# Attention in groups of four key blocks and head pairs, with keys and V on TensorE tiles

## What was changed

The attention is unrolled in Python: 164 items, each one pair of heads times up to four key blocks of one query tile. Per item TensorE forms two scores, 64 rows of queries as weights and up to 512 keys moving, on two row tiles (one per head); two heads' V are 64-column weights on two column tiles and the transposed attention weights move past them, so that the output is accumulated transposed and turned back once a turn, after a copy to SBUF by ScalarE. One scan per head covers up to 512 keys and starts from the last product of the group before it; a 1 is fed in on the diagonal, in place of the mask. Scores, sigmoids, weights and their transposes in SBUF have two buffers per head of the pair; the sigmoid's buffer is also the buffer of the weights. ScalarE copies three quarters of the transposes, VectorE one quarter. To make room, the masks of the DeltaNet stage are freed before the attention, and one gain is loaded at the start of the output projection. Cut to its core:

```diff
-    HS = H // 2
     PAIRS = g.QKT // 2
-    NEW_BLOCK, PAST_BLOCK = g.TILES, g.TILES + 1
+    PAST_BLOCK, NEW_BLOCK = g.TILES, g.TILES + 1
     SCALE = float(DD) ** -0.5
-    MASKED = -1e30
+    WIDEST = 4
+    HALF = WIDEST * P
+    ONE_PAST = 2 * HALF
...
+    def groups(turn):
+
+        if turn == 0:
+            return [(PAST_BLOCK, 2)]
+        out, end = [], turn
+        while end > 0:
+            out.append((max(end - WIDEST, 0), min(end, WIDEST)))
+            end -= WIDEST
+        return out
+
+    TURNS = g.T17
+    items = [(turn, gi, j, first, blocks) for turn in range(TURNS) for gi, (first, blocks) in enumerate(groups(turn)) for j in range(PAIRS)]
+    N = len(items)
...
+    def on_dve(i, e):
+
+        return e == 0 and i % 2 == 1
+
...
+        fresh = g.sb("a_fresh", [P, HALF + P], at=life)
+        two = lambda name: [[g.sb(f"a_{name}{b}{e}", [P, HALF], at=life) for e in range(2)] for b in range(2)]
+        keep, A, AT = (two(n) for n in ("keep", "A", "AT"))
+        beta = A
+        prod = g.sb("a_prod", [P, H, ONE_PAST + 1], at=life)
...
+        Z = [[g.psum(f"a_z{b}{e}", [P, HALF], at=life) for e in range(2)] for b in range(2)]
+        TR = [g.psum(f"a_tr{e}", [P, WIDEST, P], at=life) for e in range(2)]
+        acc = [g.psum(f"a_acc{b}", [P, PAIRS, P], at=life) for b in range(2)]
+
...
+        def span(i):
+
+            turn, gi, j, first, blocks = items[i]
+            right = ONE_PAST if gi % 2 == 0 else HALF
+            return right - blocks * P, right
...
-                    for h in range(HS):
-                        head = a * HS + h
-                        mm = nc.tensor.matmul(Z[a][0:n, h, :], QZ[b][:, head, 0:n], KT[:, head // 2, bass.ds(key * P, P)],
-                                              start=True, stop=True)
...
+                def score(i):
+                    turn, gi, j, first, blocks = items[i]
+                    n, W = rows_of(turn), blocks * P
+                    if i == first_item[turn]:
+                        pe.wait_ge(s_q[turn % 2], (turn // 2 + 1) * 16)
+                        if turn == 1:
...
+                        after(pe, s_beta[e], i - 1)
+                    for e in range(2):
+                        half = slice(e * DD, (e + 1) * DD)
+                        nc.tensor.matmul(Z[i % 2][e][0:n, 0:W], q_in[turn % 2][half, j, 0:n], KT[half, j, first * P:first * P + W],
+                                         start=True, stop=True, tile_position=(e * DD, 0)).then_inc(s_z[e], 1)
+
+                def turn_over(i, e):
+                    turn, gi, j, first, blocks = items[i]
+                    n = rows_of(turn)
+                    pe.wait_ge(s_a[e], i + 1)
+                    after(pe, s_ev[e], i)
+                    for k in range(blocks):
+                        tr = nc.tensor.transpose(TR[e][:, k, 0:n], A[i % 2][e][0:n, k * P:(k + 1) * P], g.ident[0:n, 0:n])
+                    tr.then_inc(s_t[e], 1)
+
+                def weigh(i):
+                    turn, gi, j, first, blocks = items[i]
+                    n, b = rows_of(turn), turn % 2
+                    for e in range(2):
+                        pe.wait_ge(s_ev[e], i + 1)
+                    if i == first_item[turn] and turn >= 2:
+
+                        pe.wait_ge(end_dve.sem, end_dve(turn - 2, "o_n"))
+                    for k in range(blocks):
+                        for e in range(2):
+                            head = 2 * j + e
+                            mm = nc.tensor.matmul(acc[b][e * DD:(e + 1) * DD, j, 0:n], V[:, first + k, head * DD:(head + 1) * DD],
+                                                  AT[i % 2][e][:, k * P:k * P + n], start=(i == first_item[turn] and k == 0), stop=True,
+                                                  skip_group_check=True, tile_position=(0, e * DD))
+                    mm.then_inc(s_v, 1)
...
+                def turn_back(turn):
+
+                    n, b = rows_of(turn), turn % 2
+                    pe.wait_ge(s_accT, turn + 1)
+                    for j in range(PAIRS):
+                        tr = nc.tensor.transpose(acc[b][0:n, j, :], accT[:, j, 0:n], g.ident[:])
+                    tr.then_inc(s_fin, 1)
+
+                score(0)
+                for i in range(N + 2):
+                    if i + 1 < N:
+                        score(i + 1)
+                    if 0 <= i - 1 < N:
                         turn_over(i - 1, 0)
-                        weigh(i - 2, 1)
-                        score(turn, b, i, 1)
                         turn_over(i - 1, 1)
-                        weigh(i - 1, 0)
-
-                    later_steps(pe, 2, last, step)
-                    turn_over(last, 0)
-                    weigh(last - 1, 1)
-                    score_next(0)
-                    turn_over(last, 1)
-                    weigh(last, 0)
-                    score_next(1)
-                    weigh(last, 1)
-
-                score(0, 0, 0, 0)
-                score(0, 0, 0, 1)
-                turns(pe, body)
+                    if i - 2 >= 0:
+                        weigh(i - 2)
+                    for turn in range(TURNS):
+                        if min(last_item[turn] + 3, N + 1) == i:
+                            turn_back(turn)
 
...
+                def keeping(i, e):
+                    turn, gi, j, first, blocks = items[i]
+                    n, W = rows_of(turn), blocks * P
+                    act.wait_ge(s_z[e], i + 1)
+                    after(act, s_scan[e], i - 1)
+                    nc.scalar.activation(keep[i % 2][e][0:n, 0:W], Z[i % 2][e][0:n, 0:W], ACT.Sigmoid, scale=-SCALE).then_inc(s_keep[e], 1)
+
+                def taking(i, e):
+                    turn, gi, j, first, blocks = items[i]
+                    n, W = rows_of(turn), blocks * P
+                    after(act, s_t[e], i - 1)
+                    nc.scalar.activation(beta[i % 2][e][0:n, 0:W], Z[i % 2][e][0:n, 0:W], ACT.Sigmoid, scale=SCALE).then_inc(s_beta[e], 1)
+
...
+                for i in range(N + 2):
+                    if i < N:
+                        keeping(i, 0)
+                        keeping(i, 1)
+                        taking(i, 0)
+                    if 0 <= i - 1 < N and not on_dve(i - 1, 0):
+                        take(i - 1, 0)
+                    if i < N:
+                        taking(i, 1)
+                    if 0 <= i - 1 < N:
+                        take(i - 1, 1)
...
-                    def walk(i, a):
-                        G = g0 + i
-                        dve.wait_ge(s_keep[a], G + 1)
-
-                        after(dve, s_carry[a], G + turn + 1)
-                        after(dve, s_a[a], G)
-                        nc.vector.tensor_tensor_scan(flat(prod[a], n), flat(keep[a], n), flat(carry[a], n), 0.0,
-                                                     ALU.mult, ALU.add).then_inc(s_scan[a], 1)
-                        dve.wait_ge(s_scan[a], G + 1)
-                        nc.vector.tensor_copy(carry[a][0:n, :, P:P + 1], prod[a][0:n, :, 0:1]).then_inc(s_carry[a], 1)
...
+                V3.tensor_copy(fresh[:, HALF:HALF + P], g.ident[:]).then_inc(s_set, 1)
...
+                def walk(i, e):
+                    turn, gi, j, first, blocks = items[i]
+                    n, W, head = rows_of(turn), blocks * P, 2 * j + e
+                    left, right = span(i)
+
+                    after(dve, s_a[e], i - PAIRS + 1)
+                    after(dve, s_scan[e], i - PAIRS + 1)
+                    if gi == 0 and turn and len(groups(turn - 1)) > 2:
+                        V3.memset(prod[:, head, ONE_PAST:ONE_PAST + 1], 0.0)
+                    if gi and gi % 2 == 0:
+                        V3.tensor_copy(prod[0:n, head, ONE_PAST:ONE_PAST + 1], prod[0:n, head, 0:1])
+                    start = 0.0 if gi == 0 else prod[0:n, head, HALF:HALF + 1] if gi % 2 else prod[0:n, head, 0:1]
+                    dve.wait_ge(s_keep[e], i + 1)
+                    V3.tensor_tensor_scan(backward(prod[0:n, head, left:right]), backward(keep[i % 2][e][0:n, 0:W]),
+                                          backward(fresh[0:n, 0:W] if gi else fresh[0:n, HALF + P - W:HALF + P]), start, ALU.mult, ALU.add).then_inc(s_scan[e], 1)
...
+                for i in range(N + 1):
+                    if i < N:
+                        walk(i, 0)
+                    if 0 <= i - 1 < N and on_dve(i - 1, 0):
+                        take(i - 1, 0)
+                    if i < N:
+                        walk(i, 1)
...
+                    pool.wait_ge(s_beta[e], i + 1)
+                    G_.tensor_tensor(A[i % 2][e][0:n, 0:W], prod[0:n, head, left + 1:right + 1], beta[i % 2][e][0:n, 0:W], ALU.mult).then_inc(s_a[e], 1)
...
+                sp.dma_start(hn[:], g.ins["g_pre_ffn"][0].partition_broadcast(P)).then_inc(s_rows, 16)
```

More of the change, by code:

```diff
@@ L136, in build @@
             g.s_kv = g.sem("a_kv")
-            delta(nc, g)
+            with ExitStack() as until_solved:
```

(98 more changed lines are left out.)

241 lines of the change are left out of this document (53 added, 188 removed).

## The program it belongs to

```python
z = einsum('bqhd,bkhd->bhqk', q, k) * SB_HEAD_DIM ** -0.5
earlier = k_pos[None, :] < q_pos[:, None]
log_keep = where(earlier, log_sigmoid(-z), 0.0)
log_w = log_sigmoid(z) + cumsum(log_keep, axis=3, reverse=True) - log_keep
a = where(earlier, exp(log_w), 0.0)
out = einsum('bhqk,bkhd->bqhd', a, v)
```

## Where the time went without the edit

| what | value |
|---|---|
| time, median of three runs | 4026.25 us (4022.25 to 4033.62) |
| span of the profiled execution; its own time is the slowest run's, 4033.62 us | 4033.6 us |
| busy over the span: TensorE, VectorE, ScalarE, GpSimd | 3440.7, 1573.2, 865.2, 816.3 us |
| mean granted TensorE clock over the span | 0.924 |
| attention: start of the first scan, start of the last transpose | 1710.6 us, 2508.7 us |
| attention: copy of four transposes to SBUF, VectorE / ScalarE, mean | 691 / 591 ns |
| attention: sigmoid of 128x512 scores, ScalarE, mean | 597 and 593 ns |
| attention: GpSimd product 128x512, mean | 1233 ns |
| attention: VectorE copy that hands on a product, x242, mean | 234 ns |
| attention, once a turn on VectorE: sum, mean, scaling by the root, gain | 675, 482, 679, 933 ns |
| output projection: 128x512 matmul records x544, busy | 243.9 us |

### One profiled run, no edit

How to read it: one execution, slowest core, us unless ns; L and a number is a source line. 1 busy time by engine, 2 the same in 40 slices (tenths; PEclk the granted TensorE clock), 3 DMA queues, 4 the chain that set the end, 5 groups by cost and what they waited for, 6 DMA issues and landing times. The chain is left out here.

```text
span 4033.6 us, 65844 instructions
## 1 busy us (share of the span) xinstructions
PE 3440.7 (85%) x23227; PEld 2453.1 (61%) x23228; DVE 1573.2 (39%) x2849; ACT 865.2 (21%) x1750; POOL 816.3 (20%) x761
## 2 busy tenths in 40 slices
PE   5699999899688888768888998999199999899970
PEld 1245454587477777668888987455066666566640
DVE  0131313030456656568888888222311111011126
ACT  0111111111111111134454554222011111111111
POOL 0000000000243333235444544000300000000014
PEclk8799999999699999879999999999599999999985
DMA  7411111111132222200000002233367667956348
GB/s 276 165 41 64 41 58 42 47 39 46 29 100 93 76 101 85 84 20 16 10 10 10 5 5 93 97 109 114 142 230 293 237 229 262 397 214 226 112 152 298
DMA packets 226873, 470.94 MB, mean 117 GB/s; under 512 B 20940, under 2 KB 63588, under 8 KB 225780
## 3 DMA queue, kind: packets, MB, share of 16 engines
q1 hardware_dynamic: 169720, 331.01, 23.1%
q10 hardware_dynamic: 44704, 100.48, 6.9%
q0 software_dynamic: 12384, 38.59, 2.9%
HBM read 354.81 MB, written 115.21 MB: 117 GB/s over the span
## 5 line engine op out<-in xcount | busy, mean ns | idle before, releaser
L592 PE MATMUL p_pm<-hT,w_in 128*128 128x512 f32 (+1 forms) x1600 | 563.5, 515 | 9.7 <-issue 8.1
L592 PEld LDWEIGHTS p_pm<-hT,w_in 128*128 128x128 f32 x1600 | 305.2, 191 | 268.0 <-issue 241.0
L1677 DVE TENSOR_TENSOR_SCAN a_prod<-a_keep,a_carry 128x516 f32<-128x516 f32 (+1 forms) x276 | 422.9, 1532 | 35.7 <-issue 28.5
L1765 POOL TENSOR_TENSOR a_A<-a_prod,a_beta 128x512 f32<-128x512 f32 (+1 forms) x276 | 343.2, 1247 | 421.7 <-DVE a_prod L1677 269.1
L2409 DVE TENSOR_TENSOR e_h_<-e_sg,e_pu 128x128 f32<-128x128 f32 x162 | 46.5, 287 | 829.7 <-PE e_pu L2299 829.7
L1533 PE MATMUL a_z<-keysT,a_QZ 128*128 (+2 forms) x2208 | 330.8, 297 | 40.3 <-DVE a_QZ L1724 39.5
L1533 PEld LDWEIGHTS a_z<-keysT,a_QZ 128*128 128x128 f32 (+1 forms) x2208 | 290.1, 204 | 45.2 <-issue 27.4
L2299 PE MATMUL e_pg<-e_wg,e_xT 128*64 128x256 f32 x2592 | 302.4, 387 | 16.2 <-DMA e_wu<-in_w_up 13.8
L2311 PE MATMUL e_py<-e_wd,e_hT 128*64 128x512 f32 x1296 | 313.9, 603 | 0.0
L2299 PE MATMUL e_pu<-e_wu,e_xT 128*64 128x128 f32 x5184 | 296.8, 273 | 0.0
L2299 PEld LDWEIGHTS e_pu<-e_wu,e_xT 128*64 128x64 f32 x5184 | 288.7, 137 | 11.6
(11 more groups left out here) (320 smaller groups left out, 4212.1 us busy)
## 6 DMA issues: line engine op xcount, KB each, us to landing
e_wg<-in_w_gate SPq DMA_DIRECT2D x32, 2048.0 KB, 9.3
e_wu<-in_w_up SPq DMA_DIRECT2D x32, 2048.0 KB, 15.1
e_wd<-in_w_down SPq DMA_DIRECT2D x32, 2048.0 KB, 16.9
w_ada<-in_w_ada SPq DMA_DIRECT2D x12, 2048.0 KB, 15.3
y_d<-d_zero SPq DMA_DIRECT2D x16, 1536.0 KB
y_d<-e_y_ ACTq DMA_DIRECT2D x162, 128.0 KB, 4.1
w_in<-in_w_in ACTq DMA_DIRECT2D x8, 1796.0 KB, 9.0
conv_d<-conv_out ACTq DMA_DIRECT2D x48, 256.0 KB, 2.0
```

What stands on the lines that cost most here:

```text
L592: mm = nc.tensor.matmul(out[:, 0:n], w[:, k, col:col + P], hT[:, k, a:a + n], start=(k == 0), stop=(k == KT - 1))
L1677: nc.vector.tensor_tensor_scan(flat(prod[a], n), flat(keep[a], n), flat(carry[a], n), 0.0, ALU.mult, ALU.add).then_inc(s_scan[a], 1)
L1765: G_.tensor_tensor(A[a][0:n], prod[a][0:n, :, 1:P + 1], beta[a][0:n], ALU.mult).then_inc(s_a[a], 1)
```

## Expected

TensorE was taken to bound the attention stage, and VectorE and ScalarE after the change; 4026 less 798 plus 585 gave 3813, say 3815 us, with 3745 to 3895 us holding 8 times in 10.

## On the chip

New time over old: 0.9698, so faster.

The changed kernel took 3907.58 us (median of four runs, 3903.72 to 3912.38) against 4025.79 us, a ratio of 0.9698 (95% interval 0.9684 to 0.9712): 118 us faster, outside the range of 3745 to 3895 us around the 3815 us that were forecast. The profiled execution took 3912.38 us, its span is 3910.6 us. The change is all in the attention: from its first scan to the first matmul of the output projection it took 811.8 us before and 686.2 us after; everything else went from 3221.8 to 3224.4 us.

What follows compares the result with a forecast made beforehand.

Steps and rivals of the forecast that it cites:

- TensorE bounds the stage: Attention stage, 798 us before: TensorE, busy 93% in the stretch shown, was said to bound it, VectorE close behind at 83%.
- TensorE's new costs: Attention: V products about 126 us, scores 124 or 247 us, transposes 187.2 us; TensorE falls from 812 to 437 or 560 us.
- Then VectorE and ScalarE set the pace.: Attention after the change: VectorE about 505 us (scans 423 us) and ScalarE about 490 us were to set the pace.
- The 585 us for the stage: Attention stage expected at 585 us instead of 798, since two nearly equally loaded engines waiting in order won't run gap-free.
- The slower ending that was named: Attention: row tiles don't overlap, TensorE's clock drops, 560 us become over 850, total about 4080 us; slower by over 0.3%: 0.04.
- The gain loaded at the next stage: Stage after attention: the load of one gain moves there and costs some 3 us at most.

## Review

### Why the prediction was wrong

**The main cause.** The kernel got 118 us faster, but not because TensorE does less. With both new matmul forms undone (scores of two heads side by side on half of the array's rows each; V as the weights) and the scores narrow again, TensorE doing all that it did before, the kernel still took 3920.8 us (before on the same chip: 4035.1), 114 us less. Two other things that the change brought cost about half of that each when put back alone. A memset after every scan, about the 147 us that VectorE was relieved of, cost 53 us. A drain at each change of turn (the first scores of a query tile wait until the tile before is nearly through, much as in the kernel before) cost 55 us. Whether the two add up was not tried, so that they make up the gain is likely but not shown; the new double buffers were not tried by themselves. The gain that was expected beyond that is held back by VectorE's scan and GpSimd's product, which slow each other while both read SBUF (the exclusion, below): with one of the scan's two inputs in PSUM the kernel took 3791.1 us, 119 us less than the change as it stands.

**"TensorE bounds the stage".** Half right. In the steady steps before the change it is busy without a gap (10.00 of 10 us). But the forecast took 93% busy for a stage full of TensorE's work, and its 812 us for scores, products with V and transposes add up groups whose records overlap: all of TensorE's records together kept it busy for 693 us. Of the 812 us that the stage took up to the first matmul of the output projection it was idle for 119 us, and its busy time held stretches at the lower of its two clock levels after the gaps: the same work took 693 us there and 641 us once the turns ran into each other. So TensorE's work alone did not hold the stage at 798 us. The Trainium skill, "Trainium Kernel Development and Optimization", section Best Practices, says to judge the distance to the roofline by MFU and the busy share of weight loads, not by matmul busy time; here weight loads were 666 of 812 us before, 82%, against 85% for matmuls, so the second of these measures would have warned no better.

**TensorE's new costs.** Right in direction, too low for V. The products with V were put at 126 us, by the 57 ns a record of the expert matmul, and measured 173.6 us, 79 ns a record; the scores were given as 124 us if the row tiles overlap and 247 us if not, and measured 181.8 us. A record of 512 columns costs 306 ns of busy time on half the rows (137.3 us for 448) and 492 ns on all of them (220.5 us for 448), so the row tiles do overlap, not fully. The sum, 552 us with the transposes' 196.3 us, lies inside the 437 to 560 us that were given, but the turning back of the output, another 12.9 us, was left out of them.

**"Then VectorE and ScalarE set the pace."** This is the step that failed. The amounts were near, 505 us forecast for VectorE and 516 us measured in the stage, 490 and 419 us for ScalarE. But GpSimd was not in the sum at all, and it ended with 529 us, the busiest engine beside TensorE (33.5 us of it a multiplication by a gain that the change moved there from VectorE). Its product is unchanged, 512 columns in 1.18 us when alone; in the changed kernel it took 1.68 us on average, since a product and a scan that meet delay one another: alone they take about 1.2 us each, and when they meet one of them often takes about 2.0 us. With one input of the scan in PSUM they still overlap, and take 1.18 and 1.27 us. The rows of before had it already: scans of 1.21 us at the least and 1.53 us on average. VectorE's 505 us held these delays, since its largest term, 423 us, was the scans as measured there; with one input in PSUM VectorE was busy for 414 us. ScalarE's order was the other suspect: issuing the next item's sigmoid ahead of the copies gave 25 us and made products longer still, 1.81 us; and with the exclusion gone, issuing both of them ahead gave nothing (3799.1 against 3791.1 us).

**The 585 us for the stage.** The forecast counted from the first scan to the last transpose, 798 us before. By that count the change took 669 us (1713.0 to 2382.0 us of its trace), and 550 us with the exclusion gone (1712.2 to 2262.3 us). So the missing 84 us are covered by this one term, which was not in the sum. That 585 us lies near the 550 is partly luck: it was 505 us with a guessed allowance for gaps, not a sum. The Trainium skill, "SBUF — State Buffer", section Who interferes with whom, says that a VectorE instruction with two SBUF inputs contends with a GpSimd instruction that reads SBUF, and that one with at most one SBUF input, outside VectorE's two-port modes, does not. The traces agree with both (products of 1677 ns against 1182 ns). The Trainium skill, "SBUF — State Buffer", section Summary: rules for kernel authors, says that the second to issue fully blocks until the first finishes. The trace agrees with that only in part: six scans and six products of 512 columns passed in 12.5 us (2216.8 to 2229.3 us of the changed kernel's trace), less than the 14.7 us that they take one after the other at 1.27 and 1.18 us each.

**What hid TensorE's gain.** The new forms are worth 86 us with the exclusion gone (3878.1 us without them and 3791.1 us with them, both with the scan's input in PSUM), and 7 us in the change as it was made (3916.7 against 3907.6 us, within the noise). The longer of two bounds hides the shorter: with TensorE's old forms and no exclusion the stage takes 653.5 us, with the new forms and the exclusion 686.2 us, and with the old forms and the exclusion 691.8 us, hardly more than the longer of the two. The slower ending that was named, row tiles that don't overlap and a falling clock, did not occur; the mean clock of the stage went from 0.91 to 0.89.

**The gain loaded at the next stage** was put at 3 us at most; all stages other than the attention together grew by 2.6 us.

### What to carry to other kernels

When a change takes work from the engine that seems full, add up every other engine that will then run closer together, and look in the rows for instructions whose mean is well above their minimum: a scan of 1.53 us that takes 1.21 us alone already shows that something delays it, and the timeline shows what runs beside it. Where a two-input VectorE instruction and GpSimd share a stage, try one of the inputs in PSUM; here that was worth as much as the whole change. Read an engine's need from its busy time in steady steps at full clock, and count the changes of turn apart: a full steady step (10.00 of 10 us) and a change with half as many records in the same time (46 against 92) want different remedies.

### What the runs showed of the hardware that was not expected

Less TensorE work made a slower kernel. With only the products with V in their old form the kernel took 3960.7 us (four runs, 3954.0 to 3976.3); with the scores on all 128 rows again as well, which costs TensorE more, it took 3916.7 us. In the same 100 us of the stage, first the former, then the latter:

```profile
2000.00:2100.00 100.00, 91.21 (x475) 69.96 (x474) 59.83 (x80) 47.06 (x106) 62.87 (x43) 0.71 0.04 11
```

```profile
2000.00:2100.00 100.00, 95.69 (x604) 73.08 (x604) 77.69 (x99) 62.55 (x135) 79.01 (x52) 1.00 0.04 12
```

The granted clock was 0.71 and 475 records passed in one, 1.00 and 604 in the other: the engine that was kept busier stayed at 2.4 GHz, the other spent part of the time at 1.2 GHz and showed nearly the same busy share. Over the stage the means were 0.85 and 0.97. Why this kernel fell to the lower level more than the changed kernel, which has still less work and a clock of 0.89, was not tried.
